# A layer step on eight cores: attention keys' products dealt between the indexer's scoring pairs, and weight splitting dealt anew to VectorE and GpSimd

## The edit

- The attention keys' 24 chunk products (3 matmuls each; 16 of 512 columns, 8 of 16) no longer stand ahead of the scores: three come before the first pair, two after each pair up to the sixteenth, the last eight behind the pairs. The pairs wait for their own queries alone.
- Two more slots for high and low parts are laid over memory that is free once the inputs are split; the ring's slots are given by a table. Blocks 2 to 9 are split ahead of the values' eviction, by ScalarE and VectorE.
- The low parts of the values' block, the four gate blocks and the four retention query blocks are GpSimd's, all others VectorE's. GpSimd makes none between the values' block and the first gate's, and then one after each of the first seven rotations.
- The four gates stand behind units 0 to 3; before, the first stood ahead of unit 0.
- Selection steps are dealt to other places, and splits are put between the steps: ScalarE rounds a block ahead of its count, VectorE subtracts while ScalarE counts.
- The small copies of new queries are one instead of four, and the queries' low parts follow one behind.

```diff
-IK, AV, IQ, AK, AQ, RG_FIRST, KV_FIRST, RG_REST, RQ, KV_SECOND, OUT, UP, DOWN, BLOCKS = (
-    0, 1, 2, 6, 7, 11, 12, 16, 19, 23, 27, 35, 35 + FF, 35 + 2 * FF)
+IK, AV, IQ, AK, AQ, KV_FIRST, RG, RQ, KV_SECOND, OUT, UP, DOWN, BLOCKS = (
+    0, 1, 2, 6, 7, 11, 15, 19, 23, 27, 35, 35 + FF, 35 + 2 * FF)
 RING, RAW_EARLY, RAW_MID, RAW_X, RAW_LATE = 8, 3, 8, 9, 5
...
+RING_SLOTS = (4, 0, 6, 7, 5, 1, 2, 3, 8, 9, 0, 4, 5, 6, 7, 1, 2, 3, 1, 0, 1, 2, 3, 4, 5, 6, 7)
+
+
 def ring_slot(b):
-    return b % RING if b < RQ else (b - RQ) % RING
+    return RING_SLOTS[b]
...
 def by_pool(b):
-    return b in (1, 3, 5, 7, 9) if b < 10 else b not in (20, 22, 24, 26)
+    return b == AV or RG <= b < KV_SECOND
...
-    plan = {("ik", 0): [6, 7], ("iq", 0): [8], ("iq", 1): [9], ("iq", 2): [10], ("iq", 3): [11], ("ix", 2): [12],
-            ("ix", 6): [13], ("ix", 10): [14], ("ak", 0): [15], ("aq", 3): [16], ("kv", 0): [17], ("kv", 1): [18],
-            ("kv", 3): [19], ("kv", 4): [20], ("kv", 5): [21], ("kv", 6): [22], ("rq", 0): [23, 24, 25, 26]}
-    return plan
+    return {("iq", 0): [11], ("ix", 2): [12], ("ix", 6): [13], ("ix", 10): [14], ("aq", 3): [15], ("kv", 0): [16],
+            ("kv", 1): [17], ("kv", 2): [18], ("kv", 3): [19], ("kv", 4): [20], ("kv", 5): [21], ("kv", 6): [22],
+            ("rq", 0): [23, 24, 25], ("rq", 1): [26]}
...
-    slots = [("aq", 2), ("aq", 3)] + [("kv", i) for i in range(TILES) for _ in range(2 + (i % 3 == 0))]
-    slots += [("rq", i) for i in range(2) for _ in range(2)]
-    slots += [("kv", i) for i in range(TILES, KV_UNITS - 2) for _ in range(2 + (i % 3 == 0))][:SELECT_STEPS - len(slots)]
+    steps = [(("aq", 3), 2), (("kv", 0), 1)] + [(("kv", i), 3 if i < 4 else 2) for i in range(1, TILES)]
+    steps += [(("rq", 0), 1), (("rq", 1), 2)] + [(("kv", i), n) for i, n in enumerate((2, 3, 3, 1, 3, 3, 4), TILES)]
+    slots = [slot for slot, n in steps for _ in range(n)]
     assert len(slots) == SELECT_STEPS
...
     region = [early, top]
+    w_more = place_in(region, "w_hi_lo_more", [P, 2, 2, D], F32R)
     rl, rlS = place_in(region, "relued", [P, 4, 512]), place_in(region, "relued_s", [P, LS])
-    barred = place_in(region, "barred", [P, SEQ])
     region = [early, top]
...
     junk = place("junk", [P, SEQ], BF16, at=top)
+    barred = nc.alloc_sbuf_tensor_at("barred", [P, SEQ], F32, offset=top - 2 * SEQ)
     mask, mask_s = place("mask", [P, SEQ], at=top - 2 * SEQ), place("mask_s", [NEW, LS])
...
                 return ([(k_done, 3), (v_done, TILES)] + [(q_done, m + 1) for m in range(PAIRS)] + [(k_done, 6)]
-                        + [(q_done, PAIRS + m + 1) for m in range(PAIRS)] + [(g_done, 1)] + [(kv_done, TILES)] * 4
-                        + [(g_done, m + 2) for m in range(PAIRS - 1)] + [(rq_done, 2)] * 4 + [(kv_done, KV_UNITS)] * 4)[b]
+                        + [(q_done, PAIRS + m + 1) for m in range(PAIRS)] + [(kv_done, TILES)] * 4
+                        + [(g_done, m + 1) for m in range(PAIRS)] + [(rq_done, 2)] * 4 + [(kv_done, KV_UNITS)] * 4)[b]
             first, done = (OUT, m_done) if b < UP else (UP, u_done) if b < DOWN else (DOWN, d_done)
...
+        def part(i, b):
+            slot = ring_slot(b)
+            return w[i][:, slot] if slot < RING else w_more[:, slot - RING, i]
+
         def split_hi(act, b):
             raw_landed(act, b)
-            if b >= RING:
+            if ring_slot(b) >= RING:
+
+                act.wait_ge(x_lo, TILES)
+            elif before_in_ring(b) is not None:
                 act.wait_ge(*last_use(before_in_ring(b)))
-            nc.scalar.activation(w[0][:, ring_slot(b)], raw(b), ACT.Copy).then_inc(w_hi, 1)
+            nc.scalar.activation(part(0, b), raw(b), ACT.Copy).then_inc(w_hi, 1)
             eng.wait_ge(w_hi, b + 1)
-            kind.tensor_tensor(w[1][:, ring_slot(b)], raw(b), w[0][:, ring_slot(b)].bitcast(F32),
+            kind.tensor_tensor(part(1, b), raw(b), part(0, b).bitcast(F32),
                                ALU.subtract).then_inc(w_lo[by_pool(b)], 1)
-
-        def splits_lo(eng, kind, slot, pool):
-            for b in splits.get(slot, ()):
-                if by_pool(b) == pool:
-                    split_lo(eng, kind, b)
...
                 weights_in(b)
-                if b == IQ + 3:
+                if b == AQ + 1:
                     constants_in()
...
                     act.dma_start(toep_d[:, :, 0:TOEP], repeated(toep[:], 1, NEW)).then_inc(toep_out, 16)
-            for b in (2, 3):
+            for b in range(2, AQ + 3):
                 split_hi(act, b)
...
                 nc.scalar.activation(av[0:n, t], av_place(t)[0:n, 0:P], ACT.Copy, scale=rs_col[0:n, t:t + 1]).then_inc(v_part, 1)
-            for b in (4, 5):
-                split_hi(act, b)
+            split_hi(act, AQ + 3)
...
             def select(slot):
+                blocks = [*splits.get(slot, ())]
                 for s in selects.get(slot, ()):
+                    if blocks:
+                        split_hi(act, blocks.pop(0))
                     if s == CLASSIFY:
...
                                          accum_out=c_sum[:, 1:2]).then_inc(sl_act, 1)
+                for b in blocks:
+                    split_hi(act, b)
...
                     nc.scalar.activation(kT[0][:, groups[g]], kf[:, g], ACT.Copy).then_inc(k_hi, 1)
-                    split((n, g))
-                    select((n, g))
                 act.wait_ge(k_new, first // 2 + 1)
...
                 nc.scalar.activation(qT[0][:, m], aqf[:, m, 0:P], ACT.Copy).then_inc(q_hi, 1)
-                split(("aq", m))
-                select(("aq", m))
+            select(("aq", PAIRS - 1))
...
                     for k in range(2):
-                        split(("rq", k))
                         select(("rq", k))
-                split(("kv", i))
                 select(("kv", i))
...
                 power(cells, cells).then_inc(scaled, 1)
-            for b in range(2, 6):
-                if by_pool(b):
-                    split_lo(pool, nc.gpsimd, b)
-
-            def split(*slots):
-                for slot in slots:
-                    splits_lo(pool, nc.gpsimd, slot, True)
-
-            split(*[("ik", g) for g in range(2)], *[("iq", m) for m in range(PAIRS)], *[("ix", j) for j in range(16)], ("ak", 0),
-                  *[("aq", m) for m in range(PAIRS)])
             pool.wait_ge(const_in, CONST)
...
             def rotate_queries(i):
-                split(("rq", i))
                 for half in range(2):
...
+            split_lo(pool, nc.gpsimd, RG)
             for i in range(KV_UNITS - 1):
                     rotate_queries(1)
-                split(("kv", i))
                 rotate_keys(i)
+                if i < RQ - RG + PAIRS - 1:
+                    split_lo(pool, nc.gpsimd, RG + 1 + i)
             pool.wait_ge(barred_too, 1)
...
             def split(slot):
-                splits_lo(dve, nc.vector, slot, False)
+                for b in splits.get(slot, ()):
+                    if not by_pool(b):
+                        split_lo(dve, nc.vector, b)
...
                                         ALU.add).then_inc(mean, 1)
-            split_lo(dve, nc.vector, 2)
+            for b in range(2, AQ + 3):
+                split_lo(dve, nc.vector, b)
             for i, t in enumerate(value_order):
...
                                                ALU.mult, ALU.add).then_inc(v_kept, 1)
-            split_lo(dve, nc.vector, 4)
+            split_lo(dve, nc.vector, AQ + 3)
...
             def select(slot):
+                blocks = [b for b in splits.get(slot, ()) if not by_pool(b)]
                 for s in selects.get(slot, ()):
...
                     count(s)
+                    if blocks:
+
+                        split_lo(dve, nc.vector, blocks.pop(0))
                     if s < BIT_STEPS:
                         settle_rank(s - CLASSIFY - 1)
+                for b in blocks:
+                    split_lo(dve, nc.vector, b)
...
-            def keys(n, first, banks, new):
+            def keys(first, banks, new):
                 for g in range(2):
...
                     nc.vector.tensor_tensor(kf[:, g], banks[g], rs[:, groups[g]], ALU.mult).then_inc(k_raw, 1)
+                for g in range(2):
                     dve.wait_ge(k_hi, first + g + 1)
                                             ALU.subtract).then_inc(k_lo, 1)
-                    split((n, g))
-                    select((n, g))
                 dve.wait_ge(k_done, 3 * (first // 2) + 3)
             dve.wait_ge(scale_kept, 3)
-            keys("ik", 0, (bank[5], bank[6], bank[7][:, P:MINE]), kiS)
-            def queries_low(m, n, new):
+            keys(0, (bank[5], bank[6], bank[7][:, P:MINE]), kiS)
+            def queries_low(m, n):
                 dve.wait_ge(q_hi, n + 1)
                 nc.vector.tensor_tensor(qT[1][:, m], aqf[:, m, 0:P], qT[0][:, m].bitcast(F32), ALU.subtract).then_inc(q_lo, 1)
```

(79 more changed lines are left out.)

## What the kernel has to compute

```python
a = rms_norm(x, g_pre_mix)
proj = a @ w_in
rq, rk, rv, rg, aq, ak, av, iq, ik, iw = jnp.split(proj, SPLIT_OFFSETS, axis=-1)
...
idx = jax.nn.relu(jnp.einsum('bqhd,bsd->bqhs', qi, ki).astype(jnp.float32) * (IDX_DIM ** -0.5))
score = jnp.einsum('bqhs,bqh->bqs', idx, w.astype(jnp.float32) * (IDX_HEADS ** -0.5))
score = jnp.where(admissible[None], score, -jnp.inf)
sel_score, sel = lax.top_k(score, n_sel)
...
mix = jnp.concatenate([o_ret.astype(x.dtype), o_att.astype(x.dtype)], axis=-1) @ w_out
h = x + rms_norm(mix, g_post_mix)
f = rms_norm(h, g_pre_ffn) @ w_up
f = jnp.square(jax.nn.relu(f)) @ w_down
y = h + rms_norm(f, g_post_ffn)
```

## The kernel as it stood

| what | us |
|---|---|
| median of 2 runs | 496.37 (487.1 and 505.64) |
| the profiled execution's own time | 485.77 |
| its span, slowest core (core 0) | 484.2 |
| spans of the 8 cores | 476.3 to 484.2 |

### One profiled run, no edit

One profiled execution on the slowest core, in us unless ns is written; L12 is line 12 of the kernel. 1 busy time (PEld: TensorE's weight loads), 2 busy tenths in 40 slices (PEclk: granted clock), 3 DMA queues, 4 the chain that ended last, 5 costly groups with the idle time before them and its releaser, 6 DMA issues.

```text
span 484.2 us, 7578 instructions; the slowest of 8 cores (476.3 to 484.2 us)
## 1 busy us (share of the span) xinstructions
PE 434.1 (90%) x2943; PEld 374.2 (77%) x2943; DVE 211.5 (44%) x570; ACT 158.9 (33%) x272; POOL 118.4 (24%) x100
## 2 busy tenths in 40 slices
PE   2999999669679999959999989998899999999992
PEld 2789898348468875526777767897799999999992
DVE  1592356687775875477745366112411111000003
ACT  2761324533554566353652156210311111000000
POOL 3684124511343524331222340001300000000002
PEclk9999899959969999987999989799699999999997
DMA  8662444321411120460000399049577888850001
GB/s 212 214 186 99 119 130 157 103 81 51 141 44 45 45 88 0 137 94 1 1 1 0 134 300 313 18 150 311 187 222 265 262 268 275 270 184 1 0 1 49
DMA packets 23306, 62.44 MB, mean 129 GB/s; under 512 B 4824, under 2 KB 9064, under 8 KB 23272
## 3 DMA queue, kind: packets, MB, share of 16 engines
q1 hardware_dynamic: 21232, 60.37, 39.9%
q10 hardware_dynamic: 2040, 1.60, 1.1%
HBM read 60.72 MB, written 1.24 MB: 128 GB/s over the span
## 4 chain that ended last, share of the span: by engine, by line
PE 42%; issue 38%; DVE 10%; ACT 3%; DMA 3%; POOL 3%; ACTq 1%; DVEq 0%; POOLq 0%
PE wide L1289 8%; PE wide L1290 8%; PE wide L1291 8%; PE wide L1312 3%; PE wide L1337 3%; DVE score L1036 3%; PE wide L1376 2%; DMA w_iw_raw<-in_w_iw 2%; ACT junk L607 2%; PE wide L1474 1%; PE wide L1325 1%; PE wide L1336 1%; PE wide L1311 1%; PE wide L1355 1%; DVE drop L918 1%
## 5 line engine op out<-in xcount | busy, mean ns | idle before, releaser
L1289 PE MATMUL wide<-w_hi_lo,x_hi_lo 128*128 128x512 f32 (+1 forms) x160 | 65.7, 411 | 0.2 <-DVE w_hi_lo L453 0.2
L1290 PE MATMUL wide<-w_hi_lo,x_hi_lo 128*128 128x512 f32 (+1 forms) x160 | 64.4, 402 | 0.0
L1291 PE MATMUL wide<-w_hi_lo,x_hi_lo 128*128 128x512 f32 (+1 forms) x160 | 64.1, 400 | 0.0
L453 POOL TENSOR_TENSOR w_hi_lo<-w_raw_early,w_hi_lo 128x1024 fp32r<-128x1024 f32 x18 | 44.7, 2489 | 53.7 <-ACT w_hi_lo L449 53.7
L607 ACT ACTIVATE junk<-score,key 128x1024 bf16<-128x1024 f32 x32 | 36.7, 1146 | 35.6 <-DVE key L922 35.6
L758 POOL TENSOR_TENSOR r_columns<-mean_squares,minus_half 128x1 f32<-128x1 f32 (+1 forms) x6 | 3.2, 548 | 178.9 <-DVE mean_squares L1241 178.9
L1325 PE MATMUL wide<-h_gained,w_raw_x 128*128 128x144 f32 x288 | 39.6, 302 | 2.9 <-ACT h_gained L725 2.9
L1325 PEld LDWEIGHTS wide<-h_gained,w_raw_x 128*128 128x128 f32 x288 | 38.5, 203 | 3.4 <-issue 2.5
L1289 PEld LDWEIGHTS wide<-w_hi_lo,x_hi_lo 128*128 128x128 f32 (+1 forms) x160 | 28.7, 179 | 10.3 <-issue 1.0
L1291 PEld LDWEIGHTS wide<-w_hi_lo,x_hi_lo 128*128 128x128 f32 (+1 forms) x160 | 28.5, 178 | 9.6
L1290 PEld LDWEIGHTS wide<-w_hi_lo,x_hi_lo 128*128 128x128 f32 (+1 forms) x160 | 28.7, 179 | 8.5
(11 more groups left out here) (271 smaller groups left out, 897.2 us busy)
## 6 DMA issues: line engine op xcount, KB each, us to landing
w_raw_mid<-in_w_blocks SPq DMA_DIRECT2D x30, 512.0 KB, 5.0
w_raw_early<-in_w_blocks SPq DMA_DIRECT2D x27, 512.0 KB, 3.3
w_raw_x<-in_w_blocks SPq DMA_DIRECT2D x27, 512.0 KB, 4.7
w_raw_late<-in_w_blocks SPq DMA_DIRECT2D x15, 512.0 KB, 5.6
x_in<-in_x_p SPq DMA_DIRECT2D x7, 512.0 KB, 5.4
near<-toeplitz_scratch SPq DMA_DIRECT2D x8, 128.0 KB, 4.9
x_own<-in_x_p SPq DMA_DIRECT2D x1, 512.0 KB, 6.7
barred<-in_barred SPq DMA_DIRECT2D x1, 512.0 KB, 4.1
```

What stands on the lines that cost most here:

```text
L453: kind.tensor_tensor(w[1][:, ring_slot(b)], raw(b), w[0][:, ring_slot(b)].bitcast(F32), ALU.subtract).then_inc(w_lo[by_pool(b)], 1)
L1289: nc.tensor.matmul(out, lhs[0], rhs[0], start=first, stop=False)
L1290: nc.tensor.matmul(out, lhs[0], rhs[1], start=False, stop=False)
L1291: return nc.tensor.matmul(out, lhs[1], rhs[0], start=False, stop=last)
```

## Forecast, written ahead of the run

TensorE was taken to bound the kernel, with holes where VectorE's chains hold it up. Savings of 12 and 2 (scoring), 5 and 7 sum to 26 us, less 5 given back: 466 us from 487.1, between 457 and 480.

## Timing with the edit

The kernel now needs 2.3% less time.

| | kernel before | changed kernel |
|---|---|---|
| median, us | 487.49 | 475.33 |
| lowest and highest, us | 484.52 to 505.64 | 472.27 to 477.77 |
| profiled execution, us | 485.77 | 476.37 |
| span of the slowest core, us | 484.2 (core 0) | 474.8 (core 2) |

The ratio is 0.9767 (95% interval 0.9728 to 0.9806): 2.3% faster, about 12 us. That it is faster is clear of noise; that it is faster by more than 2% is not settled. Two executions of the kernel before (499.82 and 505.64 us) fell in a slower state of the chip, and the ratio leaves them out.

The account below looks back on a forecast made before the run.

Parts of the forecast that it names:

- the three places that the forecast named: TensorE's holes in the scoring stage, the first units and around the retention queries, 26 us saved in sum.
- Scoring: Scoring stage: VectorE's chain of some 17 us lets attention queries start near 92.5 instead of 104.6, 12 us saved, plus about 2.
- The forecast's other 2 us: Attention queries behind the scores: they start at a higher clock, worth about 2 us.
- GpSimd's silence: Scoring stage: without GpSimd's subtraction, VectorE's additions take about 0.83 us, not 2.67; counted within the 12 us saved.
- First units: Ahead of the first state product and on to about 145 us: 7.8 us wait and 3 us slowness close, net 5 saved.
- retention queries: Around the retention queries: of 6.9 us waiting and about 2 lost to the clock, 7 saved of 9.
- what is given back: New holes, VectorE behind in units 1 to 3, and clock drops probably take 5 us back.
- its way to the other side: Ahead of the values' eviction: eight VectorE subtractions late for want of raw slots, VectorE behind in units; kernel ends at 488 us.
- The tail: Output and MLP stages at the end: TensorE's own work, which only shifts.

## Afterwards

### Why the forecast of 466 us came near, and why 9 of the expected 21 us were missing

The kernel went from 487.5 to 475.3 us, inside the range of 457 to 480, on the side that was forecast. The gain was 12 us instead of 21. It came from the three places that the forecast named; two steps missed: what ends the scoring stage, and how much new waits give back.

**Main cause of the gain.** TensorE used to make the attention keys' products (13.8 us) and then to score at the pace of VectorE's additions, standing still for 8.7 us. Dealing the products between the scoring pairs fills that time. With them put back ahead of the pairs and all else changed, the kernel took 481.56 us instead of 475.33: 6.2 us of the 12 are this alone. No other part that was tried alone is worth as much.

**Scoring: forecast 14 us, measured 10.1 on the slowest cores.** From the first keys' product to the first attention query the stretch went from 32.3 to 23.4 us, where the forecast had 20.2. It priced VectorE's chain (17 us) and took it for the end of the stage. The chain did not set the end: a pair with two chunks of keys takes TensorE 2.5 us, so the time from the start of one pair to the next (83.35, 85.85, 88.33) was TensorE's own work, without a wait, and the eight chunks of 16 columns add 2.7 us. The sum of TensorE's work should have been worked out beside VectorE's, and the larger taken. The forecast's other 2 us, for a faster clock in the attention queries behind the scores, came out as 1.2 us on the slowest core and as 4.3 us on five of the eight cores; the slowest one lost its clock there a second time.

**GpSimd's silence.** The forecast counted the long additions (2.67 us for 0.76) among what is saved. They are real, but with two of GpSimd's subtractions put back among the pairs the kernel took 473.64 us, no slower than 475.33. Once TensorE sets the pace of a stage, VectorE's long operations sit in slack. The page "SBUF — State Buffer" of the Trainium skill, section "Who interferes with whom", says that a VectorE instruction with two inputs in SBUF contends with a GpSimd instruction that reads SBUF; the traces agree, with 2.50 us against 0.75 for the addition.

**First units: forecast 5 net, measured 5.9; retention queries: forecast 7, measured 5.6.** Both were near in size. The forecast charged 2 us for each gate, since its low part now comes from GpSimd, which also stretches VectorE's small operations. TensorE waited for GpSimd ahead of three gates, 0.7 to 1.0 us each; what the stretching cost, no run separates. How much of the two gains is the new dealing of selection steps is known: with the old dealing put back these two stretches lose 3.6 and 2.5 us. The remainder, 2.3 and 3.1 us, goes with the places of splits and gates; no run took these apart.

**The term that failed: what is given back, forecast 5 us, measured 12.5 on the slowest cores.** It has two parts, and each was undone by itself; both together were not tried.

- 8.9 us ahead of the keys (6.9 at the median of the eight cores). The forecast named splits that arrive late only as its way to the other side, and put the cause in the raw slots and the number of subtractions. The number was not it: with seven of the eight subtractions still ahead, TensorE had no wait. The slots were a small part: with the constants moved, ScalarE still waited 2.1 us for the last block. The main cause was the order of the loads: eleven loads of constants were issued between block 8's weights and block 9's and held back block 9's load for 3.3 us after its slot was free. ScalarE waited 6.66 us for block 9, the values' eviction (ScalarE and VectorE writing the values out of TensorE's banks) stood behind that split and began at 63.2 us instead of 54.1, and TensorE waited 4.0 us and then ran slow. With only block 9's split moved behind the eviction the kernel took 467.68 us; with only the constants moved behind block 9's load, 469.24 us.
- 3.6 us between the tenth and the thirteenth state product. The forecast looked for new waits in units 1 to 3 and gave the classification no price of its own. It is one of the 44 steps that were dealt out by count, and took VectorE 6.3 us where a step takes 1.9. In its new place it stood behind two other steps and ahead of unit 11's values, and TensorE waited 3.5 us for these. With one step moved so that it stands one unit later, the kernel took 468.77 us.

**The dealing of selection steps as a whole is worth about 1 us.** With the old dealing in the changed kernel the time was 476.57 us against 475.33, which the runs don't tell apart: what the new one wins in the first units and at the retention queries (6.1 us), it mostly gives back at the classification (4.6 us).

**The tail.** From the thirteenth state product to the end the two kernels differ by 0.3 us, as forecast.

### What to carry to other kernels

When work is moved ahead of something that used to run first, follow its data back to the issuing queue: here one block's load behind eleven others cost 6.1 to 7.6 us, about half of what the whole change brought. When two chains are laid side by side, price both, since the shorter one stops to matter; and when equal "steps" are dealt out by count, look up the one that isn't equal. A wait of TensorE of several us was paid twice here: by itself, and by the slow clock behind it. And a slowest core can be slow by its clock alone, so look at a stretch on all eight cores before its length is put down to the change.

### What the runs showed of the hardware

- The 18 small matmuls of the row scales took 4.32 us behind a wait of 4.0 us, and 2.35 us on the slowest core of the kernel before, which had not waited; the indexer queries behind them took 9.8 us instead of 7.9. All eight cores of the changed kernel waited there, 2.5 to 4.9 us, and took 4.0 to 4.3.
- No wait was no guarantee. In the kernel before and in the runs with block 9's split or the constants moved, 22 cores came to these matmuls without a wait: 14 took 2.35 us and eight took 3.1 to 4.0. Core 5 of the kernel before is one of the eight. From 62 to 64 us its TensorE was busy all the time and the granted clock was 0.50:

```profile
62.00:64.00 2.00, 2.00 (x11) 1.78 (x10) 0.69 (x1) 0.00 (x0) 0.00 (x0) 0.50 0.06 18
```

  So the 4.32 us that followed a wait of only 0.8 us, on the slowest core with the constants moved, can't be put down to that wait.
- The same happened in the attention queries. The stretch from 106 to 112 us of the changed kernel, core 0 and then core 2 of the same execution (length; busy TensorE, weight loads, VectorE, ScalarE, GpSimd; granted clock, DMA share, GB/s):

```profile
106.00:112.00 6.00, 6.00 (x47) 5.41 (x46) 4.18 (x10) 1.23 (x2) 0.00 (x0) 1.00 0.05 13
```

```profile
106.00:112.00 6.00, 6.00 (x26) 4.86 (x25) 3.61 (x8) 1.23 (x2) 0.00 (x0) 0.52 0.00 0
```

  Core 2 had 0.52, close to the lower level of 1.2 GHz, and 26 matmuls where core 0 had 47. It had been busy without a wait since 67 us; 24 narrow matmuls (16 columns each) had run from 101.9 to 104.6 us, on both cores. Core 2 took 11.8 us for the attention queries and core 0 8.7; the spans were 474.8 and 465.9 us. So the slowest core of an execution is set in part by which cores lose the clock. Why one core did and the other did not stays open.
- Loads of few bytes are not cheap for the queue that issues them: the eleven loads, of 2 to 512 KB, held it for 0.43 us each (one of them 1.45), and for 6.2 us together. A load of 512 KB behind them was held back by 3.3 us of this.
